# Packed constants, matmul-spread rows and longer key stores in a two-layer streaming encoder

### What is the reference?

```python
# layer 0: one input projection, differential attention beside a gated spatial MLP
z = einsum('btd,de->bte', rmsnorm(x, norm_g0), w_in0)            # 1024 -> 7 * 512
q, k, v, g_a, u_b, v_b, g_b = split(z)
s = q @ k * 64**-0.5 + rel_bias[t5_bucket(k_pos - q_pos)]        # 4 heads, two maps each
w = softmax(s1) - lam * softmax(s2)                              # causal by chunks of 64
out_a = rmsnorm(w @ v, subln_g0) * 0.8 * silu(g_a)
zv = layernorm(gelu(v_b)) * gv_ln_g0 + gv_ln_b0
out_b = gelu(u_b) * (tril(w_s0) @ zv + b_s0) * silu(g_b)
x = x + concat(out_a, out_b) @ w_out0
# layer 1: gated convolution module
a, b, g = split(einsum('btd,de->bte', rmsnorm(x, norm_g1), w_in1))
c = depthwise_conv31(a * sigmoid(b)) + b_dw1
x = x + (silu(layernorm(c)) * silu(g)) @ w_out1
return rmsnorm(x, final_g), new keys, new values, conv states
```

### What was edited?

All constants of 128 rows come in one load (`pack`), the weights of the spatial gate in the layout in which they are used. The rows that were loaded with one copy for each partition (`gv_ln_g0`, `gv_ln_b0`, `subln_g0`, the four lambdas) come as one row, and a float32 matmul with a column of ones spreads them (`SETR`). The near-key bias is no longer written to DRAM and read back in shifted windows: 64 matmuls of 16 columns take shifted windows of a one-hot table as stationary operand (`SETN`). The prompt's keys are stored by tile in runs of 2 KB for each partition, where a run had 512 B. GpSimd asks for the seven weight blocks first, without the wait for the second token tile; its memsets and the load of `w_out0` come later, as a piece (`SETM`).

```diff
 def work_order():
     out = [("X", n, 0) for n in range(3)]
-    out.extend([("A0", 0, 0), ("SETB", 0, 0), ("A0c", 0, 0), ("A0b", 0, 0), ("A0", 1, 0), ("A0c", 1, 0), ("A0b", 1, 0)])
-    out.extend((k, n, 0) for k in ("K", "V", "Q") for n in range(2))
-    out.extend((k, 0, 0) for k in ("G2", "SETN", "G2b", "G1", "SETW", "G2c", "SETC", "G0", "G1b", "G2d", "G3", "ZV"))
+    for n in range(2):
+        out.extend((k, n, 0) for k in ("A0", "A0c", "A0b"))
+    out.extend([("SETM", 0, 0), ("K", 0, 0), ("K", 1, 0), ("SETN", 0, 0), ("V", 0, 0), ("V", 1, 0), ("SETR", 0, 0), ("SETW", 0, 0), ("Q", 0, 0), ("Q", 1, 0), ("SETC", 0, 0)])
+    out.extend((k, 0, 0) for k in ("G2", "G2b", "G1", "G2c", "G0", "G1b", "G2d", "G3", "ZV"))
...
-    ko_d = dout("ko", [2, 512, SEQ])
+    ko_d = dout("ko", [2, NTILE, 128, 512])
...
     # TensorE
-            elif kind == "SETB":
-                at.wait_ge(bias_prep, 2)
-                pe.matmul(bank["pO1"][0:4, 0:384], rb8[:, :], oh[:, :], start=True, stop=True).then_inc(full["pO1"], 1)
             elif kind == "SETN":
-                at.wait_ge(bias_prep, 4)
+                at.wait_ge(bias_prep, 3)
                 for k in range(2):
                     b = uses[(*piece, k)][0]
-                    pe.matmul(bank[b][:, :], flipb[:, :], nearb[:, k, :, :], start=True, stop=True).then_inc(full[b], 1)
+                    for m in range(32):
+                        first = 255 - 128 * k - 4 * m
+                        mm = pe.matmul(bank[b][:, 16 * m : 16 * m + 16], ohb[:, first : first + 128], rbb[:, :], start=True, stop=True)
+                    mm.then_inc(full[b], 1)
+            elif kind == "SETR":
+                at.wait_ge(row1_in, 16)
+                at.wait_ge(ones1_set, 1)
+                for k, size in enumerate((512, 512, 384)):
+                    b = uses[(*piece, k)][0]
+                    at.wait_ge(*free(*piece, k))
+                    pe.matmul(bank[b][:, 0:size], ones1[:, :], row1[:, 512 * k : 512 * k + size], start=True, stop=True).then_inc(full[b], 1)
...
     # GpSimd
-        at.wait_ge(x_in[1], 16)
+        pool.memset(nhalf[:, :], -0.5).then_inc(half_ready, 1)
         for j in [1, 2, 0, 5, 4, 3, 6]:
             pool.dma_start(out=runs(w0[:, j, :, :]), in_=win0_d.ap()[j].rearrange("a p e -> p a e")).then_inc(w0_in[j], 16)
-        pool.memset(nhalf[:, :], -0.5).then_inc(half_ready, 1)
-        pool.memset(qT[:, :, :, :, :], 0.0).then_inc(q_zero, 1)
...
+            elif kind == "SETM":
+                pool.memset(qT[:, :, :, :, :], 0.0).then_inc(q_zero, 1)
...
+                for j in range(2):
+                    pool.dma_start(out=runs(wo0[:, j, :, :]), in_=wout0_d.ap()[j].rearrange("a p e -> p a e")).then_inc(wo0_in[j], 16)
...
     # SyncE
-        for n in range(2):
-            sp.dma_start(out=xg[:, n, :], in_=x_d.ap()[0, rows_of(n), :]).then_inc(x_in[n], 16)
-        sp.dma_start(out=rbt[:, :], in_=rb_d.ap()).then_inc(rb_in, 16)
...
-        for k, t in enumerate([lq1_d, lk1_d, lq2_d, lk2_d]):
-            sp.dma_start(out=lamt[:, k, :], in_=bcast_rows(t, 64)).then_inc(lam_in, 16)
+        sp.dma_start(out=xg[:, 0, :], in_=x_d.ap()[0, rows_of(0), :]).then_inc(x_in[0], 16)
+        sp.dma_start(out=pack[:, :], in_=pack_d.ap()).then_inc(pack_in, 16)
         sp.dma_start(out=cols[:, :, :], in_=cols_d.ap()).then_inc(cols_in, 16)
+        sp.dma_start(out=xg[:, 1, :], in_=x_d.ap()[0, rows_of(1), :]).then_inc(x_in[1], 16)
+        sp.dma_start(out=wst[:, :, :], in_=ws_d.ap()).then_inc(ws_in, 16)
+        sp.dma_start(out=row1[:, :], in_=rows_d.ap()).then_inc(row1_in, 16)
...
-            elif kind == "SETB":
-                at.wait_ge(*copied(*piece))
-                sp.dma_start(out=gd_d.ap(), in_=gds[:, :]).then_inc(gd_out, 16)
-                at.wait_ge(gd_out, 16)
-                for k in range(2):
-                    sp.dma_start(out=near[:, k, :, :], in_=bass.AP(gd_d, 128 * k, [[1, 128], [384, 4], [1, 128]])).then_inc(near_in, 16)
...
-                    kept = kso_d.ap() if n == SAMPLE else ko_d.ap()[seq_of(n)][:, rows_of(n)]
-                    sp.dma_start(out=kept.rearrange("(h p) t -> p h t", p=128), in_=T[:, kv_slot(kind, n), :].rearrange("p (h t) -> p h t", h=4)[:, :, 0 : width_of(n)]).then_inc(k_kept, 16)
+                    kept = kso_d.ap().rearrange("(h p) t -> p h t", p=128) if n == SAMPLE else ko_d.ap()[seq_of(n), prompt_tile(n) % NTILE].rearrange("p (h t) -> p h t", h=4)
+                    sp.dma_start(out=kept, in_=T[:, kv_slot(kind, n), :].rearrange("p (h t) -> p h t", h=4)[:, :, 0 : width_of(n)]).then_inc(k_kept, 16)
```

More of the change, by code:

```diff
@@ L366, in count_uses @@
             turn["P"] += 1
-        elif kind == "SETB":
-            use(piece, "pO1")
+        elif kind == "SETR":
+            for k, b in enumerate(("pO1", "pM", "pS0")):
+                use((*piece, k), b)
         elif kind == "SETW":
@@ L426, in build_program @@
     sct_d = din("sct", [D, 30])
-    rb_d = din("rel_bias", [32, 4])
     win0_d = din("w_in0", [7, 4, 128, 1024])
[L429 to L437, removed]
+    ws_d = din("w_s0", [128, 4, 128])
+    rows_d = din("rows", [1, 1408])
+    pack_d = din("pack", [128, 820])
     wout0_d = din("w_out0", [2, 4, 128, 1024])
@@ L443, in build_program @@
     fg_d = din("final_g", [D])
-    coh_d = din("c_oh", [32, 384])
-    cmp_d = din("c_maskp", [128, 128])
-    cms_d = din("c_masks", [128, NSAMPLE])
     cblk_d = din("c_blk", [128, 32])
-    ctri_d = din("c_tri", [128, 128])
-    cid_d = din("c_idf", [128, 128])
-    cflip_d = din("c_flip", [128, 128])
     y_d = dout("y", [2, SEQ, D])
     ys_d = dout("ys", [NSAMPLE, D])
-    ko_d = dout("ko", [2, 512, SEQ])
+    ko_d = dout("ko", [2, NTILE, 128, 512])
     vo_d = dout("vo", [2, SEQ, 512])
@@ L461, in build_program @@
     c1o_d = dout("c1o", [14, D])
-    gd_d = nc.dram_tensor("gd_scr", [4, 384], F32)
     x1_d = nc.dram_tensor("x1_scr", [33, 128, D], F32)
@@ L486, in sbs @@
         return setup.enter_context(nc.sbuf_tensor(name, shape, F32))
[L488 to L491, removed]
+    pack, row1, ones1 = sbs("packed", [128, 820]), sbs("row1", [1, 1408]), sbs("ones1", [1, 128])
+    oh4, rbd, idf = pack[:, 0:384], pack[:, 384:416], pack[:, 416:544]
+    maskp, masks, tri, bs = pack[:, 544:672], pack[:, 672:688], pack[:, 688:816], pack[:, 816:820]
+    rb8 = sbs("rb8", [128, 16])
     wst, lamt = sbs("wst", [128, 4, 128]), sbs("lamt", [128, 4, 64])
-    scf, idf, flip = sbs("scf", [128, 8, 30]), sbs("idf", [128, 128]), sbs("flip", [128, 128])
-    flipb = setup.enter_context(nc.sbuf_tensor("flipb", [128, 128], BF16))
-    nearb = setup.enter_context(nc.sbuf_tensor("nearb", [128, 2, 4, 128], BF16))
+    scf = sbs("scf", [128, 8, 30])
+    ohb = setup.enter_context(nc.sbuf_tensor("ohb", [128, 384], BF16))
+    rbb = setup.enter_context(nc.sbuf_tensor("rbb", [128, 16], BF16))
     scb = setup.enter_context(nc.sbuf_tensor("scb", [128, 8, 31], BF16))
@@ L588, in build_program @@
     out = {b: sem("out_" + b) for b in bank}
[L590 to L593, removed]
+    cols_in, pack_in, row1_in, wdw_in, ws_in = (sem(n) for n in ("cols_in", "pack_in", "row1_in", "wdw_in", "ws_in0"))
+    rows_ready, ones1_set = sem("rows_ready"), sem("ones1_set")
     w0_in = [sem("w0_in%d" % j) for j in range(7)]
@@ L734, in tensor_program @@
                 project_transposed(piece, 0 if kind == "Q" else 1)
-            elif kind == "SETB":
-                at.wait_ge(bias_prep, 2)
-                pe.matmul(bank["pO1"][0:4, 0:384], rb8[:, :], oh[:, :], start=True, stop=True).then_inc(full["pO1"], 1)
             elif kind == "SETN":
-                at.wait_ge(bias_prep, 4)
+                at.wait_ge(bias_prep, 3)
                 for k in range(2):
                     b = uses[(*piece, k)][0]
-                    pe.matmul(bank[b][:, :], flipb[:, :], nearb[:, k, :, :], start=True, stop=True).then_inc(full[b], 1)
+                    for m in range(32):
+                        first = 255 - 128 * k - 4 * m
+                        mm = pe.matmul(bank[b][:, 16 * m : 16 * m + 16], ohb[:, first : first + 128], rbb[:, :], start=True, stop=True)
+                    mm.then_inc(full[b], 1)
+            elif kind == "SETR":
+                at.wait_ge(row1_in, 16)
[4 more added lines that the diff above has]
+                    pe.matmul(bank[b][:, 0:size], ones1[:, :], row1[:, 512 * k : 512 * k + size], start=True, stop=True).then_inc(full[b], 1)
             elif kind == "SETW":
                 at.wait_ge(ws_in, 16)
+                at.wait_ge(pack_in, 16)
                 for g in range(4):
-                    tr = pe.transpose(bank["pO0"][:, g * 128 : (g + 1) * 128], wst[:, g, :], idf[:, :])
+                    tr = pe.transpose(bank["pO0"][:, g * 128 : (g + 1) * 128], wst[:, g, :], idf)
                 tr.then_inc(full["pO0"], 1)
@@ L894, in scalar_program @@
                 op.then_inc(out[b], 1)
+            elif kind == "SETR":
```

(68 more changed lines are left out.)

12 lines of the change are left out of this document (removed).

### What does the profiler show before the change?

The page is one execution under the profiler, slowest core; times in us unless marked ns, Lnnn a source line. Parts: engine busy times, 40 slices in busy tenths (PEclk is TensorE's granted clock), DMA queues, the critical chain, the costliest instruction groups (busy, mean ns, idle before and its releaser), DMA issues.

```text
span 1743.7 us, 39578 instructions; the slowest of 8 cores (1723.6 to 1743.7 us)
## 1 busy us (share of the span) xinstructions
PE 1524.9 (87%) x13452; PEld 895.1 (51%) x13452; DVE 899.5 (52%) x1802; ACT 902.3 (52%) x1852; POOL 581.7 (33%) x811
## 2 busy tenths in 40 slices
PE   3467899999999888999999767799999999999985
PEld 2234566666677545666777554344444444444432
DVE  1146566564554666665655441236364553636456
ACT  1134555656777445567777542445354353535452
POOL 2146555545444455554554460100101110010012
PEclk9789999999999999999999878999999999999997
DMA  8934421424221112211211143755544555454433
GB/s 150 173 58 72 80 78 42 110 56 110 56 73 40 57 54 74 74 50 62 74 38 62 46 99 74 163 139 143 157 126 144 158 152 155 133 168 117 136 99 145
DMA packets 129500, 174.21 MB, mean 100 GB/s; under 512 B 35092, under 2 KB 94664, under 8 KB 129304
## 3 DMA queue, kind: packets, MB, share of 16 engines
q1 hardware_dynamic: 106568, 132.36, 26.0%
q0 software_dynamic: 22736, 39.33, 12.0%
HBM read 133.71 MB, written 60.01 MB: 111 GB/s over the span
## 4 chain that ended last, share of the span: by engine, by line
PE 52%; DVE 13%; DMA 11%; issue 8%; ACT 5%; POOL 4%; SPq 4%; DVEq 1%; ACTq 0%; POOLq 0%
PE pS L842 5%; PE pO L804 5%; DMA vo<-T 5%; PE pA L830 5%; PE pB L704 5%; PE pB L830 5%; PE pA L704 5%; PE pS L830 4%; PE pM L865 3%; PE pT L865 3%; PE pS L783 3%; SPq L1484 2%; PE pA L721 2%; DMA u_scr<-u 2%; PE pB L816 2%
## 5 line engine op out<-in xcount | busy, mean ns | idle before, releaser
L939 ACT ACTIVATE PT<-pS 128x512 bf16<-128x512 f32 (+2 forms) x390 | 213.9, 573 | 86.2 <-PE pS L783 85.2
L704 PE MATMUL pA<-w,xnT 128*128 128x512 bf16 x640 | 159.3, 394 | 14.1 <-DMA w<-w_in 12.7
L804 PE MATMUL pO<-VA,PT 128*128 128x130 bf16 x2176 | 146.1, 221 | 17.7 <-DVE T L1143 15.3
L704 PE MATMUL pB<-w,xnT 128*128 128x512 bf16 x640 | 154.2, 385 | 8.1 <-ACT T L921 7.5
L842 PE MATMUL pS<-U,cw 128*32 128x512 bf16 (+3 forms) x2560 | 129.4, 345 | 26.7 <-DMA U<-u_scr 14.0
L804 PEld LDWEIGHTS pO<-VA,PT 128*128 128x128 bf16 x2176 | 134.0, 99 | 25.2 <-issue 22.3
L783 PE MATMUL pS<-qT,KT 128*128 128x256 bf16 x726 | 132.5, 275 | 10.6 <-ACT PT L939 10.6
L939 ACT ACTIVATE PT<-pM 128x512 bf16<-128x512 f32 (+1 forms) x194 | 111.4, 574 | 56.2 <-PE pM L783 56.0
L1184 DVE SCALAR_TENSOR_TENSOR u<-tb,pB 128x512 bf16<-128x512 f32 (+2 forms) x72 | 45.3, 629 | 130.7 <-PE pB L830 106.0
L830 PE MATMUL pA<-XN,w1a 128*128 128x512 bf16 (+2 forms) x432 | 96.6, 369 | 8.4 <-ACT tb L965 5.4
L704 PEld LDWEIGHTS pA<-w,xnT 128*128 128x128 bf16 x640 | 62.1, 100 | 77.6 <-issue 23.6
(11 more groups left out here) (195 smaller groups left out, 3210.1 us busy)
## 6 DMA issues: line engine op xcount, KB each, us to landing
U<-u_scr SPq DMA_DIRECT2D x224, 135.0 KB, 3.0
x_scr<-xg SPq DMA_DIRECT2D x33, 512.0 KB, 2.6
x1n<-x_scr SPq DMA_DIRECT2D x33, 512.0 KB, 4.7
xg<-x SPq DMA_DIRECT2D x32, 512.0 KB, 3.9
xt<-x_scr POOLq DMA_DIRECT2D x32, 512.0 KB, 5.8
y<-xt SPq DMA_DIRECT2D x32, 512.0 KB, 2.8
ko<-T SPq DMA_DIRECT2D x32, 256.0 KB, 4.2
vo<-T SPq DMA_DIRECT2D x32, 256.0 KB, 4.5
```

The costliest lines, as they stand in the source:

```text
L704: mm = pe.matmul(bank[b][:, :], input_of(piece[1])[:, dt, :], w0[:, j, dt, :], start=dt == 0, stop=dt == 7)
L804: mm = pe.matmul(bank[b][0:w, c * 130 : (c + 1) * 130], PT[:, p, k, o : o + w], values[:, key_slot(n, j), x, :], start=q == 0 and k == 0 a ...
L939: act.activation(out=PT[:, p % NPT, k, 0:e], in_=bank[b][:, 0:e], func=AF.Exp, scale=0.125).then_inc(out[b], 1)
```

### How long did it take before?

| | before |
|---|---|
| median of 3 runs (lowest to highest) | 1743.12 us (1739.43 to 1747.54) |
| the profiled execution, its own time | 1745.53 us |
| its span on the slowest core | 1743.7 us |
| TensorE busy in matmuls | 1524.9 us, 87% of the span |
| VectorE, ScalarE, GpSimd busy | 52%, 52%, 33% |
| DMA packets, mean size of traffic | 129,500, 174.21 MB; 35,092 packets under 512 B, 94,664 under 2 KB |

### What was expected?

The prediction took the DMA engines loading seven weight blocks to bound the start, with tile 0's late value stores ending a little later. About 11 us there plus 4 us from key stores gave 1743 - 15 = 1728 us, range 1717 to 1740.

### What happened to the run time?

The edit saved 1.2% of the run time.

The kernel after takes 1724.63 us (median of 4 runs) beside 1745.15 us before (4 runs): a ratio of 0.9883, 95% interval 0.9845 to 0.9921. The medians here count every run, but the ratios leave out those in which one die ran longer at a lower clock, as in one of these four (1816.17 us; the other three took 1722.42 to 1726.84). The forecast was 1728 us, with a range of 1717 to 1740 us.

A forecast was written before the change was run, and what follows sets the result against it.

The forecast's parts named there:

- the stream of the seven weight blocks: First 80 us: DMA engines are the bound; the last weight block lands near 76 us while TensorE mostly waits.
- a second chain, the late store of tile 0's values: SyncE's queue stands 22.86 us behind the bias table's store; values land at 78.4 us, last gate projection starts at 79.87.
- 11 us from the start: Start of layer 0: the last gate projection starts near 69 us instead of 79.87, about 11 us gained.
- 4 us from the key runs: Later in layer 0: tile 2's value store holds 13.50 us behind its key store; fewer key packets save 4 us in all.
- the weight requests no longer sit 6.80 us behind the tokens, so the last block should land near 69 us, and a little earlier because the round trip and the spread loads are gone: Start: earlier weight requests bring the last block to near 69 us; dropping round trip and spread loads adds a little.
- The small term, the spread loads: Start: with the round trip, their removal lands the last weight block only a little earlier than near 69 us.
- The strongest way to the other side: Start: early weights share DMA engines, norms of tiles 0 and 1 slip 15 us; 1748 us; over 0.5% slower had 0.05.
- The value stores land off the path: Start: without waiting for the bias round trip, value stores issue near 42 us and land before 60.
- The 64 small matmuls: Start: the added tiny matmuls cost at most 7 us, in gaps before the last weight block lands.

### Why was the prediction right in its time and wrong in its cause?

The forecast was 1728 us against 1724.6 measured (1745.2 before), and faster, as it came. That the start is bound by the stream of the seven weight blocks, and that a second chain, the late store of tile 0's values, ends close beside it, was right: in all eight kernels in which the last gate projection does not wait for that store, the first scores of layer 0 come 3.1 to 3.6 us after the last block has landed. What shortens the stream was forecast wrongly. That the sum came out near is in part luck: it had 11 us from the start and 4 us from the key runs, where the first scores came 15.6 us earlier and layer 1 began 19.2 us earlier.

**The main cause is the spread rows, together with the bias by matmuls.** The kernel before loads seven short rows (two of 512, one of 128, four of 64 elements), each into all 128 partitions. It writes the table of the near-key bias to DRAM and reads it back. With the near-key bias made by matmuls and nothing else changed, the kernel took 1743.7 us, no change (ratio 0.9998, 0.9979 to 1.0018). With the rows spread by matmuls as well, it took 1727.7 us (0.9905, 0.9874 to 0.9936): 16 us for one row load and three fp32 matmuls in place of seven loads. (The rows alone, with the table still going through DRAM, were not tried.) The last weight block landed at 64.7 us where it had landed at 76.8, the first scores of layer 0 came at 68.2 instead of 80.1. From 10 to 20 us, with the weights already asked for, the cores that loaded the rows moved 89 GB/s on the mean of eight at a DMA share of 0.17 to 0.85; with the matmuls they moved 163 GB/s, at 0.94 to 1.06. From 20 to 30 us it was 137 against 170. An estimate from these rates: (163 - 89 + 170 - 137) x 10 us = 1.07 MB didn't move, some 6 us at the 180 GB/s or so of the later stream; the 0.7 MB of the rows themselves are 4 us more; together 10 of the 12 us by which the last block lands later. Put back alone into the kernel after, the row loads cost 10 us (1734.6 us; 12 by the ratios to the kernel before, 0.9953 against 0.9883): there the DMA engines were busy throughout, but moved 166 and 165 GB/s in the two stretches where the kernel after moves 213 and 182.

**The step that failed: "the weight requests no longer sit 6.80 us behind the tokens, so the last block should land near 69 us, and a little earlier because the round trip and the spread loads are gone".** The two terms have to change places. With the wait of the weight requests for the second token tile put back alone the kernel after took 1726.6 us, 2 us more and within the noise, and the last block landed 3.3 us later for requests 9.1 us later. With that wait taken away alone, the kernel before became slower, 1759.6 us (1.0082, 1.0051 to 1.0113). The small term, the spread loads, is 10 to 12 us of the landing of the last block. So the block landed 13.0 us earlier, at 63.5 us, for requests 6.6 us earlier (medians of the eight cores).

**The strongest way to the other side, early weights that starve the first tokens and constants, is real and was priced too low.** The prediction gave it 1748 us. It is what happens in the kernel before with early requests alone (1759.6 us), and with early requests and the bias by matmuls (1753.9 us): SyncE's constants and stores are served beside the weights. With early requests alone the bias table's way through DRAM took 33.8 us, and tile 0's values landed near 90 us, when ScalarE had waited 41.9 us for them. The kernel after escapes it, with early requests too. It has fewer loads in that queue: with short key runs it still took 1733.9 us, 20 us less than the kernel before with early requests and the bias by matmuls. The row loads put back account for about half of that; which of the other loads or set-up pieces makes the rest was not tried one by one.

**The value stores land off the path: right, but hardly through an earlier start, and worth nothing alone.** The prediction had them go out late because SyncE's queue waits for the bias table. They were forecast to land before 60 us and landed near 41; ScalarE's wait for them (14.5 us on the median core) is gone. With the bias alone by matmuls that wait was gone too, but the stores began to go out hardly earlier (41.3 us against 42.1, medians): what shrank was SyncE's time to issue two of them, from 8.9 to 12.8 us to 2.1 to 2.4, and their way to landing. In the kernel after they go out at 31.8 us, as the projection of the values itself comes earlier there. The time stayed, as the last gate projection then waited for its weights until 78.6 us on the slowest core. The two chains end close together: without the hold the first scores came at 80.1 us, with it at 82.7, so the removal of this one alone had at most 2.6 us to give, and none of it shows in the time. In the kernel after, the table through DRAM put back costs 10.4 us (1735.0 us; 8 by the ratios, 0.9928 against 0.9883); the last block lands 6.0 us later there.

**The key runs of 2 KB in place of 512 B: forecast 4 us in later waits for the value stores; these waits are nearly as long as ever.** ScalarE waits 20.9 us for value stores on the median core with long runs and with short ones (20.5 and 22.6 on the mean of the eight). Short runs put back do cost 9 us (1733.9 us), of which 4.7 us are reached when layer 1 begins: 2.6 by the first scores, 2.1 in the rest of layer 0. So the place was wrong for the most part; the size to that point was close, by luck. The other 4 us or so of the difference isn't explained by any run.

**The 64 small matmuls: at most 7 us in gaps, forecast; 1.74 us, measured**, in a stretch where TensorE had to wait for weights later anyway.

Costs of the parts put back one by one into the kernel after (2 us for the request time, 10 us for the rows, 10.4 for the table, 9 for the key runs) sum to over 31 us, with 20.5 us to be had. All four of these moves also delay the last block (3.3, 10.3, 6.0 and 3.0 us, with 13.0 to be had), so they share part of one path and don't add. Nor does every part of the change pay beside the others. The kernel before with bias and rows by matmuls still asks late, loads its constants singly and stores short key runs, and took 1727.7 us. The kernel after with short key runs has early requests, the pack and another order of the set-up pieces besides, and took 1733.9 us, in overlapping intervals of the ratio (0.9874 to 0.9936 and 0.9906 to 0.9958): no gain from these shows there.

### What carries over to other kernels?

Before asking for a bulk load earlier, see what else is on the DMA engines at that time: requests that came 9 us earlier were worth at most 2 us here, and requests 6.6 us earlier cost 14 us where many small loads and a DRAM round trip stood in the other queue. A row that every partition needs was better loaded once and spread by a matmul with ones than read by 128 partitions while bulk loads were to start. Where two chains end close together, test the changes in pairs: the bias alone gave nothing, the bias with the rows 16 us.

### What did the runs show of the hardware that was not expected?

Where the queues of GpSimd (q0, the weights) and SyncE (q1) both move data, they move equal numbers of packets, of 2 KB or of 0.4 KB. Two 2 us stretches, 10 to 12 us on the slowest core, of the kernel after:

```profile
q0 software_dynamic: 98, 0.20, 63.4%
q1 hardware_dynamic: 96, 0.21, 33.8%
```

and of the kernel before with early weights, where SyncE's packets are smaller:

```profile
q0 software_dynamic: 135, 0.28, 92.2%
q1 hardware_dynamic: 130, 0.05, 16.0%
```

So SyncE's queue moved 130 small packets in 2 us beside the weights; in the kernel before it moved 765 in the 2 us from 8 to 10 us, alone. That fits the delay of everything that stands in SyncE's queue when weights are asked for early. The Trainium skill, "DMA: Bandwidth & Descriptors", section "Queues, rings and completion order", says that each DMA engine goes round robin between the queues that have work, a packet at a time. The 98 beside 96 agree with it, if a packet of the profile is what that section calls one, which no run here shows.

Row loads can hold the DMA engines without filling them: with the bias alone by matmuls, on one core, 305 packets in 6 us at 12.4% of the engines' time, and no packet of the weights that had been asked for. On three other cores 0, 4 and 13 packets of weights went in these 6 us, on the remaining four 138 to 253, so the equal turns of the queues don't hold beside the row loads. What those packets wait for, and why the other queue didn't run beside them, no view shows; that 128 partitions, on eight cores, read the same short rows would fit, but a load of the same bytes from 128 distinct rows wasn't tried. It isn't the packets' number: in the kernel after, 1,152 packets more in the packed loads moved the first scores by 1.2 us, the 896 of the row loads by 10.1 us.

The time that SyncE takes to issue two value stores isn't fixed: 2.1 to 2.8 us in the kernel after, 8.9 to 12.8 us before, and 13.9 to 20.1 us in the kernel before with early weights and the bias by matmuls, where no table goes through DRAM. Why it grows, no view shows.
